# Two blocks on eight cores: the key products moved ahead of a_u and a_v, and nine ring places for the streamed weights

## The chip, the cores and the metric

One Trainium2 chip, all 8 NeuronCores, one program per core with the core's own inputs and no traffic between cores. A core has TensorE (PE), VectorE (DVE), ScalarE (ACT), GpSimd (POOL) and SyncE (SP); SyncE only issues DMAs here. The metric is the device time of the slowest core, in us. All values are f32; `float32r` marks operands of TensorE's faster f32 product.

## What is computed

The first block (conv, a chunked mLSTM, a pooling branch, attention to a memory, an output product) works on all 512 rows and gives x1. The second block is the one that the change touches:

```python
def second_block(x, w_in, b_in, ...):
    p = einsum('btd,de->bte', h, w_in) + b_in
    a_u, a_v, q, k, v, r, a_low, g_a, g_b = split(p)
    y_a = gelu(a_u) * spatial_mix(layer_norm(gelu(a_v)))          # 128-row chunks
    log_f = log_sigmoid(a_low @ w_gate2 + b_gate) / 16
    o = gla_chunked(q, k, v, log_f)                               # decayed linear attention
    y_b = rms(o) * norm_g * silu(r)
    m = sigmoid(g_a) * y_a + sigmoid(g_b) * y_b
    h = layer_norm(ALPHA * h + m @ w_out)
    f = square(relu(h @ w_ff1)) @ w_ff2
    return layer_norm(ALPHA * h + f)
```

x is [512, 1024]; w_in has columns for a_u, a_v, v, r, g_a, g_b (1024 each) and q, k (512 each); w_ff1 is [1024, 4096], w_ff2 [4096, 1024].

## The kernel before

Each core computes x1 for all the rows that its own 64 rows depend on. In the second block it makes the keys for all 512 rows and everything else for its own 64 rows only, so the weights are used once and a core's second block is a stream of weights through TensorE.

**The stream.** `own_list()` cuts the weights of the second block into 34 loads, in the order of their use: 0 k2, 1 q2, 2-3 a_u, 4-5 a_v, 6-7 g_a, 8-9 r, 10-11 g_b, 12-13 v2, 14-15 w_out2, 16-23 ff1, 24-33 ff2. Loads 0 to 29 have 2 MB each, the last four 1 MB. `load_own(i)` (L2548) issues load i on SyncE's queue into the ring place `place_of[i]` (L541), after a wait for the product that last used this place. The queue is in order: a load that waits holds up all loads behind it. A place is 16 KB of each partition. Places 0, 1 and 2 lie over the raw and split weights of the first block (`RAW`, `WH`, `WL`), places 3 and 4 over the left operands of its output products (`y_left`), place 5 over key weights, places 6 and 7 over the turned x1 (`act_t_hi`, `act_t_lo`) that the key products read, place 8 over y.

**What SyncE waits for.** Load 1 follows the last left operand (`x_lo`); loads 2 to 5 follow the last output product (`full(sp, ("wo", 0, 1))`); load 6 the split key weights, since it takes the place of load 0; loads 7 to 10 the products with a_u and a_v whose places they take. Loads from `LATE` = 11 on wait for the last key product (`full(sp, ("k2", H - 1))`), loads from `LAST_PLACE` = 17 on for the score-weighted x1 (`bt`).

**TensorE's order** is written out by hand from L1209 on: queries, the low-rank gate, one key product, gate logits, a_u, a_v, five key products, g_a, the scores against the past (`past_products`) and inside the own rows (`level_products`), r, the weighted x1, g_b, the mixer, v2, w_out2, ff1, ff2. `keys(h, m)` makes half m of the keys of head h, 24 matmuls in bank 2 + h. ScalarE adds the bias and moves a key bank to `k2`, applies softplus and the exponentials of the decays, and the gelu of a_u and a_v; VectorE makes the decays' arguments and products, the statistics of a_v and the low parts of x1.

**The output products** (`w_out_products`) come just before: eleven of 24 matmuls each, in the order of the code, on TensorE, with split weights in slots 0 to 3 of `WH` and `WL`. The ninth (M7) uses slot 1, the tenth stands in two halves around transposes of x1, the eleventh (M4) uses slot 0.

The few lines that set the ring:

```python
place_of = [0, 8, 1, 2, 3, 4, 0, 1, 2, 3, 4]
LATE = len(place_of)
place_of += [5, 6, 0, 1, 2, 3]
LAST_PLACE = len(place_of)
place_of += [(7, 4, 5, 6, 0, 1, 2, 3)[(i - LAST_PLACE) % 8] for i in range(LAST_PLACE, len(streams))]
```

Of the kernel before, what the change touches and what calls it, by code (L numbers as in the profile page):

```python
# [123 lines left out]
def two_blocks(nc, a, out, m_spill):  # L124
# [32 lines left out]
    def place(name, shape, dt=f32, size=4):  # L157

        n = int(np.prod(shape[1:])) * size
        t = at(name, shape, top[0], dt)  # L160
        top[0] += (n + 31) // 32 * 32
        return t


    RAW = [place(f"w_raw{i}", [P, 2048]) for i in range(2)]
    WH = [place(f"w_hi{i}", [P, 2048], f32r) for i in range(2)]
    WL = [place(f"w_lo{i}", [P, 2048], f32r) for i in range(2)]
    XS = top[0]
    top[0] += 32 * K1

# [102 lines left out]


    RING = [at(f"own_w{i}", [P, 4096], o) for i, o in
            enumerate((base, base + 16 * K1, base + 32 * K1, XS, XS + 16 * K1, A + 40 * K1, TURNED, TURNED + 16 * K1, A + 16 * K1))]

    X1O = at("x1_t_chunk", [P, KC, P], NARROW)
    KEY_W = [[at(f"k2_w{h}_{s}", [P, KC, P], A + (o + 4 * i) * K1, f32r) for i, s in enumerate(("hi", "lo"))]
# [56 lines left out]
    with ctx:  # L336
# [62 lines left out]
        def full(eng, key):  # L399

            b, u = turn[key]
            eng.wait_ge(bank_full[b], u + 1)
            return bank[b]

        def free(ins, key):

            ins.then_inc(bank_free[turn[key][0]], 1)

        def drained(eng, key):

            b, u = turn[key]
            eng.wait_ge(bank_free[b], u + 1)
# [125 lines left out]
            own_blocks.setdefault(name, []).append((i, k0 % KC))  # L538
            streams.append(a["w_own"][i][:, 0:(k1 - k0) * (c1 - c0)].rearrange("p (k c) -> p k c", k=k1 - k0))

        place_of = [0, 8, 1, 2, 3, 4, 0, 1, 2, 3, 4]  # L541
        LATE = len(place_of)
        place_of += [5, 6, 0, 1, 2, 3]
        LAST_PLACE = len(place_of)
        place_of += [(7, 4, 5, 6, 0, 1, 2, 3)[(i - LAST_PLACE) % 8] for i in range(LAST_PLACE, len(streams))]

        def loads_of(i):

# [47 lines left out]
        def _(pe):  # L596
# [426 lines left out]
            def rows_product(name, b, lhs, bias=None, onto=None, begin=False, end=None, between=None):  # L1023


                dst = onto or take(b, name)
                if bias is not None:
                    add_bias(dst, bias)
                fresh, end = begin or (bias is None and onto is None), end or (None if onto else name)
                for i, k0 in own_blocks[name]:  # L1030
                    w = own_w(i)
                    for kk in range(w.shape[1]):
                        k = k0 + kk
                        x = lhs(k)
                        for e in range(2):
                            last = pe.matmul(dst[half(e), :], x, w[:, kk, 512 * e:512 * e + 512], start=fresh and k == 0,  # L1036
                                             stop=bool(end) and k == KC - 1)
                    if end and k == KC - 1:
                        give_used(last, end, i)
                    else:  # L1040
                        used(last, i)
                        if between: between(dst)
# [59 lines left out]
            def mixer_values():  # L1102

                dst = [take(4 + i, ("a_v", i)) for i in range(2)]
                for i in range(2):
                    pick = BIAS_PICK[:, i, :].to_broadcast([LO + BIAS_ROWS, P])
                    pe.matmul(dst[i][:, :], pick, BIAS[:, :], start=True, stop=False)
                for g, k0 in own_blocks["a_v"]:
                    w = own_w(g)
                    for kk in range(w.shape[1]):  # L1110
                        k = k0 + kk
                        for i in range(2):
                            last = pe.matmul(dst[i][:, :], X1O[:, k, :], w[:, kk, 512 * i:512 * i + 512], start=False, stop=k == KC - 1)  # L1113
                            if k == KC - 1: give_used(last, ("a_v", i), g)
                    if k < KC - 1: used(last, g)
# [96 lines left out]
            drained(pe, "q2")  # L1212
            turn_own(Q_ROWS, 2, 7, "q_t")
            gate_logits()
            rows_product("a_u", 2, own_x, B_AU)
            mixer_values()
            keys(1, 1)
            for h in (2, 3):
                for m in range(2): keys(h, m)
            rows_product("g_a", 6, own_x, B_GA)  # L1220
            past_products()
            level_products()
            rows_product("r", 4, own_x, B_R)
            weighted_x1()
            pe.wait_ge(u_gated, 1)
# [27 lines left out]
        def _(act):  # L1253
# [361 lines left out]
            def keys(h):  # L1615

                b = full(act, ("k2", h))
                free(act.activation(K2[:, h, :], b[:, :], ACT.Identity, bias=col(C_B2 + 20 + h)), ("k2", h))
# [16 lines left out]
            free(act.activation(QO[:, :, :].rearrange("p (e j) t -> p e j t", e=2),  # L1635
                                b[:, 0:256].rearrange("p (j e t) -> p e j t", e=2, t=OWN), ACT.Copy), "q_t")
            logits_softplus()
            b = full(act, "a_u")
            ins = act.activation(AU[:, :], b[:, :], ACT.Gelu_apprx_tanh)
            free(ins, "a_u")  # L1640
            for i in range(2):
                b = full(act, ("a_v", i))
                if i == 0: act.wait_ge(x1_done, TT)
                free(act.activation(VH[:, 512 * i:512 * i + 512], b[:, :], ACT.Gelu_apprx_tanh), ("a_v", i))
            act.wait_ge(decay_arg, 2)
            act.activation(DECAY[:, :, :], DECAY[:, :, :], ACT.Exp, scale=1 / TEMP).then_inc(decay_exp, 1)
            keys(1)
            keys(2)
            keys(3)
            act.wait_ge(level_arg, 2 * LEVELS)  # L1650
# [2 lines left out]
            act.wait_ge(x1_done, TT)  # L1653
            for j in range(TT):
                act.activation(X1H[:, j, :], RES[:, j, :], ACT.Copy).then_inc(x1_rows_hi, 1)
            for j in range(TT):

                b, n = full(act, ("past", j // 2)), min(P, PAST - j * P)
                ins = act.activation(PT[0:n, j, :], b[0:n, 256 * (j % 2):256 * (j % 2) + 256], ACT.Copy, scale=EXISTS[0:n, 0, j:j + 1])
                if j % 2: free(ins, ("past", j // 2))  # L1660
# [38 lines left out]
        def _(dve):  # L1699
# [573 lines left out]
            dve.tensor_tensor(DECAY[:, :, 0:PAST], last.to_broadcast([P, H, PAST]), CUM[:, :, 0:PAST], ALU.subtract).then_inc(decay_arg, 1)  # L2273
            dve.tensor_tensor(DECAY[:, :, LAST], CUM[:, :, LAST], last.to_broadcast([P, H, OWN]), ALU.subtract).then_inc(decay_arg, 1)

            for i in range(2):
                drained(dve, ("a_v", i))
            for i in range(2):
                ins = dve.bn_stats(BN[:, i, :], VH[:, 512 * i:512 * i + 512])
            link(ins)  # L2280
            dve.bn_aggr(MV[:, :], BN[:, :, :].rearrange("p a b -> p (a b)")).then_inc(v_var, 1)

            for h in range(2): full(dve, ("k2", h))

            for l in range(LEVELS):
# [14 lines left out]
            for n, (to, src) in enumerate(((LEVEL_K, K2[:, :, LAST]), (LEVEL_Q, QO[:, :, :]))):  # L2300
                if n: dve.wait_ge(level_qk, n)
                dve.tensor_tensor(to[:, :, :, :], LEVEL_E[:, :, :, :], src.unsqueeze(1).to_broadcast([P, LEVELS, H, OWN]),
                                  ALU.mult).then_inc(level_qk, 1)
            dve.wait_ge(v_var, 1)
            dve.wait_ge(rstd_done, R_V)
            dve.tensor_scalar(VH[:, :], VH[:, :], MV[:, 0:1], RST[:, 0:1], ALU.subtract, ALU.mult).then_inc(vhat_done, 1)

            def x1_rows_lower(j):

                dve.wait_ge(x1_rows_hi, j + 1)  # L2310
                lower(X1L[:, j, :], RES[:, j, :], X1H[:, j, :]).then_inc(x1_rows_lo, 1)

            for j in range(TT - 1): x1_rows_lower(j)

            dve.wait_ge(k_decayed, 1)
            dve.wait_ge(q_decayed, 1)
# [165 lines left out]
        def _(sp):  # L2482
# [79 lines left out]

            sp.wait_ge(x_lo, len(WO_LEFT))
            load_own(1)
            full(sp, ("wo", 0, 1))
            for i in range(2, 6): load_own(i)
            sp.wait_ge(x1_done, TT)
            sp.dma_start(HALVES[:, :], a["c_halves"]).then_inc(own_in, 16)
            sp.dma_start(CAUSAL[:, :], a["c_causal"]).then_inc(own_in, 16)
# [106 lines left out]
```

## Time and profile before

| | us |
|---|---|
| median of 3 runs (551.79 to 553.09) | 552.28 |
| the profiled execution | 549.25 |
| its span, core 2 (cores: 535.6 to 547.4) | 547.4 |
| PE / PE weight loads / DVE / ACT / POOL busy | 522.0 / 384.1 / 309.6 / 226.6 / 35.4 |
| chain that ended last: PE, DMA, DVE | 80%, 15%, 2% |
| HBM read | 111.85 MB, 205 GB/s over the span |

Times in a trace count from the core's own first instruction. A DMA's own record is its issue on the queue; the time to its landing is given beside it. The DMA share is the mean busy share of the core's 16 DMA engines. A TensorE that waits for one load after another still has a high busy share over the whole span.

### The profile page before, as it was taken

How to read it: one execution, taken by the hardware profiler on the slowest of the kernel's cores; microseconds unless marked ns; L12 is line 12 of the kernel's file. 1: busy time of each engine (PE TensorE's matmuls, PEld its weight loads, DVE VectorE, ACT ScalarE, POOL GpSimd, SP SyncE). 2: the span in 40 equal slices, each digit the busy share in tenths (PEclk: the TensorE clock that was granted, in tenths of full speed). 3: DMA queues.
4: the chain of work that ended last, by engine and by line, in shares of the span. 5: the costliest groups of instructions: out<-in, count | busy, mean ns of one | idle time of the engine just before them, and what ended most of it. 6: DMA issues, size and time to landing. Idle time of an engine off the chain costs nothing.

```text
span 547.4 us, 6827 instructions; the slowest of 8 cores (535.6 to 547.4 us)
## 1 busy us (share of the span) xinstructions
PE 522.0 (95%) x2773; PEld 384.1 (70%) x2773; DVE 309.6 (57%) x441; ACT 226.6 (41%) x299; POOL 35.4 (6%) x62
## 2 busy tenths in 40 slices
PE   7899999999999999999999999999999999999664
PEld 6877888888888888888888888744966755433221
DVE  2569659787878876678889777433276132200002
ACT  4575746667653127554463463471453100010000
POOL 0025000000000010000001021000001002000000
PEclk9899999999999999999999999989999999999998
DMA  8897448452212222221586842999979999999991
GB/s 206 247 316 265 88 153 192 87 183 78 83 72 78 77 97 77 78 78 77 163 259 115 193 175 89 332 323 345 369 236 316 352 336 330 314 338 340 346 360 64
DMA packets 14143, 112.56 MB, mean 206 GB/s; under 512 B 2012, under 2 KB 2844, under 8 KB 5408
## 3 DMA queue, kind: packets, MB, share of 16 engines
q1 hardware_dynamic: 11952, 101.08, 53.9%
q0 software_dynamic: 1792, 10.76, 9.7%
q8 instruction: 22, 0.36, 0.3%
q10 hardware_dynamic: 368, 0.28, 0.2%
q14 instruction: 9, 0.07, 0.1%
HBM read 111.85 MB, written 0.27 MB: 205 GB/s over the span
## 4 chain that ended last, share of the span: by engine, by line
PE 80%; DMA 15%; DVE 2%; SPq 1%; issue 0%; ACT 0%; POOL 0%; POOLq 0%; DVEq 0%
PE bank L613 19%; PE bank L615 19%; PE bank L614 19%; DMA own_w<-in_w_own 11%; PE bank L1036 9%; DMA w_raw_vm<-in_w_blocks 3%; PE bank L1113 3%; PE bank L708 2%; DMA w_raw<-in_w_blocks 2%; PE bank L824 2%; PE bank L1182 1%; DVE w_lo L1710 1%; PE bank L1071 1%; PE bank L1196 1%; PE bank L1091 1%; PE bank L1080 1%
## 5 line engine op out<-in xcount | busy, mean ns | idle before, releaser
L613 PE MATMUL bank<-act_t_hi,w_hi 128*128 128x512 f32 x224 | 88.0, 393 | 0.0
L615 PE MATMUL bank<-act_t_hi,w_lo 128*128 128x512 f32 x224 | 87.3, 390 | 0.0
L614 PE MATMUL bank<-act_t_lo,w_hi 128*128 128x512 f32 x224 | 87.2, 389 | 0.0
L1710 DVE TENSOR_TENSOR w_lo<-w_raw,w_hi 128x2048 fp32r<-128x2048 f32 (+2 forms) x25 | 46.4, 1863 | 36.5 <-ACT w_hi L1272 23.7
L615 PEld LDWEIGHTS bank<-act_t_hi,w_lo 128*128 128x128 f32 x224 | 42.0, 188 | 8.9
L613 PEld LDWEIGHTS bank<-act_t_hi,w_hi 128*128 128x128 f32 x224 | 42.1, 188 | 8.5
L614 PEld LDWEIGHTS bank<-act_t_lo,w_hi 128*128 128x128 f32 x224 | 42.1, 188 | 8.4
L2374 DVE BATCH_NORM_STATS2 bn<-bank 128x6 f32<-128x512 f32 x2 | 1.4, 700 | 76.5 <-PE bank L1036 76.5
L1036 PE MATMUL bank<-own_w,hidden_t 128*64 128x512 f32 x128 | 29.5, 599 | 10.5 <-DMA own_w<-in_w_own 10.5
L1272 ACT ACTIVATE w_hi<-w_raw 128x2048 fp32r<-128x2048 f32 (+1 forms) x19 | 33.7, 1773 | 8.5 <-PE bank L615 6.9
L1036 PE MATMUL bank<-own_w,x_t_chunk 128*64 128x512 f32 x128 | 30.0, 625 | 0.0
L1036 PEld LDWEIGHTS bank<-own_w,hidden_t 128*64 128x64 f32 x128 | 8.8, 136 | 29.7 <-issue 17.0
L1036 PE MATMUL bank<-own_w,h_t 128*64 128x512 f32 x128 | 28.1, 594 | 0.5 <-DVE h_t L2390 0.5
L613 PE MATMUL bank<-w_hi,y_left_hi 128*128 128x512 f32 x72 | 28.3, 394 | 0.0
L615 PE MATMUL bank<-w_hi,y_left_lo 128*128 128x512 f32 x72 | 28.1, 390 | 0.0
L614 PE MATMUL bank<-w_lo,y_left_hi 128*128 128x512 f32 x72 | 28.0, 389 | 0.0
L1862 DVE SCALAR_TENSOR_TENSOR qk<-bank,vector_columns_sb,qk 128x511 f32<-128x511 f32 (+2 forms) x24 | 17.9, 747 | 8.2 <-ACT qk L1462 7.6
L1036 PEld LDWEIGHTS bank<-own_w,x_t_chunk 128*64 128x64 f32 x128 | 9.2, 143 | 18.3 <-issue 18.3
L1036 PEld LDWEIGHTS bank<-own_w,h_t 128*64 128x64 f32 x128 | 9.8, 137 | 16.8 <-issue 16.3
L1690 ACT ACTIVATE relu_rows<-bank 128x512 f32<-128x512 f32 x4 | 2.4, 598 | 42.6 <-PE bank L1036 42.6
L613 PE MATMUL bank<-act_t_hi,k_w_hi 128*128 128x256 f32 x64 | 18.6, 290 | 0.0
L1483 ACT ACTIVATE y_left_hi<-y 128x1024 fp32r<-128x1024 f32 x9 | 9.4, 1054 | 22.1 <-PE bank L615 16.7
(391 smaller groups left out, 1108.9 us busy)
## 6 DMA issues: line engine op xcount, KB each, us to landing
own_w<-in_w_own SPq DMA_DIRECT2D x30, 2048.0 KB, 21.5
w_raw<-in_w_blocks SPq DMA_DIRECT2D x19, 1024.0 KB, 5.1
w_vo_sums<-in_vo_quadrants POOLq DMA_DIRECT2D x4, 1024.0 KB, 8.5
w_out_sums<-in_wo_quadrants POOLq DMA_DIRECT2D x4, 1024.0 KB, 9.5
own_w<-in_w_own SPq DMA_DIRECT2D x4, 1024.0 KB, 34.3
w_vo_sums<-in_vo_quadrants SPq DMA_DIRECT2D x3, 1024.0 KB, 5.6
residual<-in_x SPq DMA_DIRECT2D x4, 512.0 KB, 12.9
w_out_sums<-in_wo_quadrants SPq DMA_DIRECT2D x2, 1024.0 KB, 8.8
```

Of the source, the lines that this page charges most:

```text
L613: pe.matmul(dst, lh, rh, start=start, stop=False, skip_group_check=onto)
L614: pe.matmul(dst, lh, rl, start=False, stop=False, skip_group_check=onto)
L615: return pe.matmul(dst, ll, rh, start=False, stop=stop, skip_group_check=onto)
L708: last = pe.transpose(dst[:, tile_of(i)], src(i), IDENT[:, :])
L824: last = pe.matmul(dst[:, c:c + P + 1], PP[h % 2][:, w:w + P], V[:, i, h, :], start=i == 0, stop=i == j)
L1036: last = pe.matmul(dst[half(e), :], x, w[:, kk, 512 * e:512 * e + 512], start=fresh and k == 0, stop=bool(end) and k == KC - 1)
L1071: last = pe.matmul(dst[0:2 * THIN, :], LOW_W[:, k, :], x[:, k, :], start=k == 0 and x is TH, stop=k == KC - 1 and x is TL)
L1113: last = pe.matmul(dst[i][:, :], X1O[:, k, :], w[:, kk, 512 * i:512 * i + 512], start=False, stop=k == KC - 1)
L1272: act.activation(WH[slot_of(n)][:, c0:w], raw_of(n)[:, c0:w], ACT.Copy).then_inc(w_hi, 1)
L1483: act.activation(wo_left(x)[0][:, :, :], wo_left_of(x), ACT.Copy).then_inc(x_hi, 1)
L1710: return dve.tensor_tensor(dst, src, hi.bitcast(f32), ALU.subtract)
L1862: ins = dve.scalar_tensor_tensor(QK[:, c, back:S], b[:, 0:S - back], col(C_CW + 8 * (3 - back) + c), QK[:, c, back:S], ALU.mult, ALU.add)
```

## The change

Five edits:

1. On TensorE the five key products behind a_v go directly behind the gate logits, ahead of a_u; g_a goes behind the level products.
2. ScalarE and VectorE follow that order: the key banks, the decay's exponentials and the high parts of x1 ahead of the gelus of a_u and a_v, and VectorE's statistics of a_v behind the level operands and the low parts of x1.
3. A tenth region of memory (place 9, over the residual and the low parts of x1) joins the ring; from load 17 on nine places are in rotation instead of eight.
4. The split weights of slots 1 and 0 change their addresses, so that place 1 lies wholly over slot 1 and place 2 over slot 0. Load 2 then waits for the output product with M7 only, and load 3 (now in place 3) for the tenth.
5. `LATE` falls from 11 to 7: load 7 is the first that waits for the last key product, and takes place 5.

```diff
-    WH = [place(f"w_hi{i}", [P, 2048], f32r) for i in range(2)]
-    WL = [place(f"w_lo{i}", [P, 2048], f32r) for i in range(2)]
+    WH, WL = [], []
+    for i in (1, 0):
+        WH.insert(0, place(f"w_hi{i}", [P, 2048], f32r))
+        WL.insert(0, place(f"w_lo{i}", [P, 2048], f32r))
...
-            enumerate((base, base + 16 * K1, base + 32 * K1, XS, XS + 16 * K1, A + 40 * K1, TURNED, TURNED + 16 * K1, A + 16 * K1))]
+            enumerate((base, base + 16 * K1, base + 32 * K1, XS, XS + 16 * K1, A + 40 * K1, TURNED, TURNED + 16 * K1, A + 16 * K1, A))]
...
-        place_of = [0, 8, 1, 2, 3, 4, 0, 1, 2, 3, 4]
+        place_of = [0, 8, 1, 3, 2, 4, 0]
         LATE = len(place_of)
-        place_of += [5, 6, 0, 1, 2, 3]
+        place_of += [5, 6, 1, 3, 2, 4, 0, 5, 6, 1]
         LAST_PLACE = len(place_of)
-        place_of += [(7, 4, 5, 6, 0, 1, 2, 3)[(i - LAST_PLACE) % 8] for i in range(LAST_PLACE, len(streams))]
+        place_of += [(7, 9, 3, 2, 4, 0, 5, 6, 1)[(i - LAST_PLACE) % 9] for i in range(LAST_PLACE, len(streams))]
...
             gate_logits()
-            rows_product("a_u", 2, own_x, B_AU)
-            mixer_values()
             keys(1, 1)
             for h in (2, 3):
                 for m in range(2): keys(h, m)
-            rows_product("g_a", 6, own_x, B_GA)
+            rows_product("a_u", 2, own_x, B_AU)
+            mixer_values()
             past_products()
             level_products()
+            rows_product("g_a", 6, own_x, B_GA)
...
             load_own(1)
+            sp.wait_ge(*wo_done[M7])
+            load_own(2)
+            full(sp, ("wo", 6, 1))
+            load_own(3)
             full(sp, ("wo", 0, 1))
-            for i in range(2, 6): load_own(i)
+            for i in range(4, 6): load_own(i)
```

On SyncE's queue, from load 2 on, before. The number of a ring buffer less 163 is its place (own_w_163 is place 0, own_w_168 place 5):

```order
L2551 DMA own_w_164<-in_w_own 128x4096 [waits bank_full1]
L2551 DMA own_w_165<-in_w_own 128x4096
L2551 DMA own_w_166<-in_w_own 128x4096
L2551 DMA own_w_167<-in_w_own 128x4096
L2568 DMA mean_of_halves<-in_c_halves 128x128 [waits x1_done]
L2569 DMA causal_to_own<-in_c_causal 128x64
L2570 DMA level_masks<-in_c_level_masks 64x448
L2551 DMA own_w_163<-in_w_own 128x4096 [waits k2_w_lo]
L2551 DMA own_w_164<-in_w_own 128x4096 [waits own_w_used]
L2551 DMA own_w_165<-in_w_own 128x4096 [waits bank_full2]
L2551 DMA own_w_166<-in_w_own 128x4096 [waits own_w_used]
L2551 DMA own_w_167<-in_w_own 128x4096 [waits bank_full5]
```

The same stretch of the queue in the changed kernel:

```order
L2551 DMA own_w_164<-in_w_own 128x4096 [waits vo_first_product]
L2551 DMA own_w_166<-in_w_own 128x4096 [waits bank_full7]
L2551 DMA own_w_165<-in_w_own 128x4096 [waits bank_full1]
L2551 DMA own_w_167<-in_w_own 128x4096
L2572 DMA mean_of_halves<-in_c_halves 128x128 [waits x1_done]
L2573 DMA causal_to_own<-in_c_causal 128x64
L2574 DMA level_masks<-in_c_level_masks 64x448
L2551 DMA own_w_163<-in_w_own 128x4096 [waits k2_w_lo]
L2551 DMA own_w_168<-in_w_own 128x4096 [waits bank_full5]
L2551 DMA own_w_169<-in_w_own 128x4096
L2551 DMA own_w_164<-in_w_own 128x4096 [waits own_w_used]
L2551 DMA own_w_166<-in_w_own 128x4096 [waits bank_full2]
```

Loads 2 and 3 have waits of their own, ahead of that for bank 1. Behind load 6 (own_w_163) stood four loads that wait for a_u and a_v; now load 7 waits for bank 5, the last key product, and the loads into a_u's places stand behind it.

On TensorE, behind the gate logits (gate_w_twice), before:

```order
L1080 MATMUL bank<-a_low_t_parts,gate_w_twice 128x512 [waits bank_free7]
L1021 MATMUL bank<-bias_rows_hi_lo,half_picks 128x512 [waits bank_free2]
L1036 MATMUL bank<-own_w_164,x_t_chunk 64x512 [waits own_w_loaded1]
L1036 MATMUL bank<-own_w_164,x_t_chunk 64x512 x7
L1036 MATMUL bank<-own_w_165,x_t_chunk 64x512 [waits own_w_loaded2]
L1036 MATMUL bank<-own_w_165,x_t_chunk 64x512 x7
L1107 MATMUL bank<-bias_rows_hi_lo,row_pick 128x512 [waits bank_free5,bank_free4]
```

And in the changed kernel, the end of the five key products and what follows them:

```order
L617 MATMUL bank<-act_t_hi,k_w_lo 128x256
L1023 MATMUL bank<-bias_rows_hi_lo,half_picks 128x512 [waits bank_free2]
L1038 MATMUL bank<-own_w_164,x_t_chunk 64x512 [waits own_w_loaded1]
L1038 MATMUL bank<-own_w_164,x_t_chunk 64x512 x7
L1038 MATMUL bank<-own_w_166,x_t_chunk 64x512 [waits own_w_loaded3]
L1038 MATMUL bank<-own_w_166,x_t_chunk 64x512 x7
L1109 MATMUL bank<-bias_rows_hi_lo,row_pick 128x512 [waits bank_free5,bank_free4]
L1109 MATMUL bank<-bias_rows_hi_lo,row_pick 128x512
```

Between the gate logits and a_u there are now 120 matmuls of key products (act_t with k_w); a_v follows a_u as before, with the waits for banks 4 and 5 that ScalarE frees of the keys of heads 2 and 3.

## Rows read from the trace of the kernel before

**Rows 1.** All cores: us from first to last instruction, mean granted TensorE clock.

```profile
core 1: 536.5 us, clock 0.992
core 2: 547.4 us, clock 0.989
```

**Rows 2.** Chain that ended last, core 2, from 480 us: start us, us, what.

```profile
507.10 31.35 DMA own_w<-in_w_own
```

**Rows 3.** Waits of PE, core 2, 480 to 548 us: us in total, times, longest.

```profile
PE bank L1036 <- DMA own_w<-in_w_own: 10.5, 8, 3.2
```

**Rows 4.** Stretches of core 2; the last columns are PEclk, DMA share, GB/s.

```profile
332.00:340.00 8.00, 8.00 (x45) 6.89 (x44) 5.69 (x9) 2.39 (x5) 0.74 (x2) 1.00 0.01 1
...
398.00:402.00 4.00, 4.00 (x23) 2.01 (x23) 1.93 (x1) 2.85 (x3) 0.00 (x0) 1.00 0.26 66
...
402.00:534.00 132.00, 120.86 (x748) 62.27 (x746) 29.63 (x49) 18.57 (x30) 5.54 (x11) 1.00 1.00 337
```

**Rows 5.** Chain that ended last, core 2, 326 to 480 us.

```profile
332.62 0.87 PE bank L708 x8
...
361.42 8.71 PE bank L1036 x32
...
399.54 7.02 PE bank L1036 x32
```

**Rows 6.** Timeline of SyncE's queue, core 2: start us, us, engine, line, what.

```profile
339.00 3.00 SPq L2551 DMA_DIRECT2D own_w<-in_w_own  x4
...
351.55 0.33 SPq L2551 DMA_DIRECT2D own_w<-in_w_own  x1
...
366.74 0.33 SPq L2551 DMA_DIRECT2D own_w<-in_w_own  x1
...
399.15 0.81 SPq L2551 DMA_DIRECT2D own_w<-in_w_own  x2
```

**Rows 7.** Issue and landing of loads 1, 7, 10, 11 on core 2, in this order.

```profile
DMA to landing us min/median/max: 7.7/7.7/7.7
...
DMA to landing us min/median/max: 15.7/15.7/15.7
...
L2551 SPq DMA_DIRECT2D own_w<-in_w_own x1: 328/328/328, 384.8 to 384.8; - x1
...
DMA to landing us min/median/max: 14.0/14.0/14.0
...
DMA to landing us min/median/max: 10.8/10.8/10.8
```

**Rows 8.** Timeline of PE on core 2, where a_u, the keys and g_a begin.

```profile
360.93 0.49 PE L1021 MATMUL bank<-bias_rows_hi_lo,half_picks 48*128 48x512 f32 x1
...
384.16 0.68 PE L613 MATMUL bank<-act_t_hi,k_w_hi 128*128 128x256 f32 x1
...
399.05 0.49 PE L1021 MATMUL bank<-bias_rows_hi_lo,half_picks 48*128 48x512 f32 x1
```

**Rows 9.** A stretch of core 2; the third column from the end is PEclk.

```profile
363.00:365.00 2.00, 2.00 (x7) 0.52 (x6) 0.00 (x0) 1.99 (x4) 0.00 (x0) 0.50 1.01 328
```

**Rows 10.** Issue to landing of load 11 on cores 0 and 3, in this order.

```profile
DMA to landing us min/median/max: 9.6/9.6/9.6
...
DMA to landing us min/median/max: 7.9/7.9/7.9
```

**Rows 11.** Timelines of DVE and ACT, core 2.

```profile
374.46 0.42 DVE L2274 TENSOR_TENSOR decay<-cum_log_f 128x256 f32<-128x256 f32 x1
...
386.68 1.92 ACT L1646 ACTIVATE decay<-decay 128x2048 f32<-128x2048 f32 x1
```

**Rows 12.** Stretches of core 1, with the columns of rows 4.

```profile
336.00:344.00 8.00, 8.00 (x64) 5.76 (x64) 4.62 (x6) 4.43 (x8) 0.00 (x0) 1.00 1.01 430
...
352.00:384.00 32.00, 32.00 (x129) 16.42 (x128) 13.16 (x24) 16.13 (x21) 0.74 (x2) 0.95 1.00 326
...
388.00:393.00 5.00, 5.00 (x38) 4.06 (x39) 0.33 (x1) 1.25 (x2) 0.00 (x0) 1.00 0.28 79
```

More of the change, by code:

```diff
@@ L1637, in _ @@
             logits_softplus()
[L1638 to L1644, printed above, removed]
+            keys(1)
             act.wait_ge(decay_arg, 2)
             act.activation(DECAY[:, :, :], DECAY[:, :, :], ACT.Exp, scale=1 / TEMP).then_inc(decay_exp, 1)
-            keys(1)
             keys(2)
@@ L1655, in _ @@
                 act.activation(X1H[:, j, :], RES[:, j, :], ACT.Copy).then_inc(x1_rows_hi, 1)
+            b = full(act, "a_u")
+            ins = act.activation(AU[:, :], b[:, :], ACT.Gelu_apprx_tanh)
+            free(ins, "a_u")
+            for i in range(2):
+                b = full(act, ("a_v", i))
+                free(act.activation(VH[:, 512 * i:512 * i + 512], b[:, :], ACT.Gelu_apprx_tanh), ("a_v", i))
             for j in range(TT):
@@ L2274, in _ @@
             dve.tensor_tensor(DECAY[:, :, LAST], CUM[:, :, LAST], last.to_broadcast([P, H, OWN]), ALU.subtract).then_inc(decay_arg, 1)
[L2276 to L2281, printed above, removed]
             for h in range(2): full(dve, ("k2", h))
@@ L2303, in _ @@
                                   ALU.mult).then_inc(level_qk, 1)
-            dve.wait_ge(v_var, 1)
-            dve.wait_ge(rstd_done, R_V)
-            dve.tensor_scalar(VH[:, :], VH[:, :], MV[:, 0:1], RST[:, 0:1], ALU.subtract, ALU.mult).then_inc(vhat_done, 1)
             def x1_rows_lower(j):
@@ L2313, in _ @@
             for j in range(TT - 1): x1_rows_lower(j)
+            for i in range(2):
+                drained(dve, ("a_v", i))
+            for i in range(2):
+                ins = dve.bn_stats(BN[:, i, :], VH[:, 512 * i:512 * i + 512])
+            link(ins)
+            dve.bn_aggr(MV[:, :], BN[:, :, :].rearrange("p a b -> p (a b)")).then_inc(v_var, 1)
+            dve.wait_ge(v_var, 1)
+            dve.wait_ge(rstd_done, R_V)
+            dve.tensor_scalar(VH[:, :], VH[:, :], MV[:, 0:1], RST[:, 0:1], ALU.subtract, ALU.mult).then_inc(vhat_done, 1)
             dve.wait_ge(k_decayed, 1)
```

## The prediction

> **What bounds the kernel now.** I read the cores' spans first. Of two neighbouring cores one runs ahead and the other sets the time: core 1 ends at 536.5 us, core 2 at 547.4 us [rows 1]. Then the chain that ended last: its last long piece is a transfer of own_w [rows 2]. This last load is issued at 507.10 and lands 31.35 us later, at 538.5; the span ends 8.9 us behind it. TensorE waits 10.5 us for such loads in the last 68 us [rows 3].
>
> So the end is the landing of load 33 plus 8.9 us, and TensorE has some 10 us to spare. What counts is when the stream of loads has work, how fast it runs, and where it stands still.
>
> Core 2's stretches answer that [rows 4]. Their last two columns are the DMA share and GB/s. From 332 to 340 us core 2 moves 1 GB/s: load 1 has landed, and loads 2 to 5 wait for the last output product. From 398 to 402 us it moves 66 GB/s: load 10 has landed, and load 11 waits for the last key product. From 402 to 534 us the share is 1.00, at 337 GB/s. There a ring place is always freed while older loads are still under way. A ninth place gives such a stream nothing to do that it hasn't already: I price that edit at nothing, hidden behind the queued loads.
>
> **The change, part by part.** All on core 2; loads are numbered as in the code.
>
> *Two early loads.* TensorE's tenth output product stands in two halves around eight transposes of 0.87 us and ends at 332.6 us [rows 5]. A half is 12 matmuls at some 0.23 us, 2.8 us; so the product with M7 ahead of it ends at 332.6 - 5.6 - 0.9 = 326.1 us. Loads 2 and 3 are issued then, 13 and 6.5 us earlier than at 339.00 [rows 6]. They fill the first hole. The products with a_u and a_v don't wait for loads now, so that alone gives nothing: it is a gain only if what comes behind moves up too.
>
> *What comes behind doesn't.* Load 6 still waits for the key weights, until 351.55 [rows 6]. From load 1's landing, just ahead of 332 us [rows 4], loads 2 to 6 are five transfers of 6.2 us; the stream has run dry near 363 us. Before, load 7 followed at 366.74 and landed at 382.4 [rows 6, 7], and 8 to 10 as a_u and a_v freed their places. Now load 7 waits for the last key product.
>
> *When that is.* The keys move to where a_u starts, 360.93 us; before, these five products took from 384.16 to 399.05, 14.9 us [rows 8]. Add the clock: a_u's 32 matmuls took 8.71 us where g_a's, the same in form, took 7.02 [rows 5], since the clock stood at 0.50, its level of 1.2 GHz, around 363 to 365 us [rows 9]. What TensorE did before that fall is unchanged, so the keys now pay these 1.7 us. Load 7 is issued at 360.9 + 14.9 + 1.7 = 377.5 us, 10.8 later than now. The stream is empty from 363 to 377.5: a hole of some 14 us takes the place of those at 332 to 340 and at 398 to 402.
>
> *The restart.* Issued into an empty queue, load 1 took 7.7 us and load 11 10.8 [rows 7]; on cores 0 and 3 load 11 took 9.6 and 7.9 [rows 10]. I take 9.4, the mean of the three for load 11, which like load 7 is issued with another right behind it; 7.7 and 10.8 are the ends. Load 7 lands at 386.9.
>
> *Loads 8 to 11.* Their places come free by 393 us at the latest (load 8's with load 7's, a_u's two, a_v's first), ahead of the stream. Each has 2.1 MB, 6.2 us at 337 GB/s; as some small transfers share the way I take 6.3. Load 11 lands at 386.9 + 25.2 = 412.1 us. Before, it landed at 399.15 + 10.8 = 410.0 [rows 6, 7]. **The stream is 2.1 us late.** The ends of this sum: without the fall of the clock, with the quick restart and with 5.4 us a load, the pace of loads 8 to 10 before (load 10 landed at 384.8 + 14.0, 16.4 us behind load 7 [rows 7]), it is 375.8 + 7.7 + 21.6 = 405.1, 4.9 us early. With 10.8 and 6.4 (the 326 GB/s of rows 12) it is 413.9, 3.9 us late.
>
> *From load 11 on* both kernels have a full queue and equal bytes, so the difference stays. The other engines add nothing. TensorE's work is the same in another order. On ScalarE the decay's exponential now stands ahead of the drains of key banks 4 and 5, which a_v needs near 386 us: its argument is ready at 374.9, it takes 1.92 us [rows 11], and with a table load and two drains it is over by 380. VectorE's statistics of a_v now stand ahead of the level masks; g_a and r, 7.02 us each, cover them.
>
> **The pair.** Why 6.3 us and not 5.4? Neighbours are some 8 us apart: core 1 has its second hole at 388 to 393 us, core 2 at 398 to 402 [rows 4, 12]. Core 1, ahead, runs at 430 GB/s while its neighbour is in its first hole, and at 326 when both are at work [rows 12]. A hole in one core is one third lent and two thirds lost. Before, the holes of a pair hardly overlap. Now they are 14 us long and 8 apart: for 6 us neither core moves anything, and when core 2 restarts, its neighbour is streaming again.
>
> The Trainium skill (HBM Reference, Specifications (TRN2)) has the two cores of a pair share one domain's bandwidth, 425 GB/s for a core alone and about 358 for each of two. The 430 of the trace agrees, the 326 lies below. An estimate from that page's 358 is 5.9 us a load and 23.4 for the four, which would leave the stream 0.3 us late, the outcome of rival 1.
>
> **The rivals.**
> 1. *The hole only changes its place.* If the restart takes 7.9 us, as on core 3, and loads 8 to 11 run at the 6.2 us of 337 GB/s, load 11 lands at 410.2: +0.2, 549.5 us by the profiled run and 552.5 by the median. For it: core 2, the slowest, has the longest restart of those shown, so it loses most by the old hole. Against it: core 0 restarts in 9.6 us at present and stands to lose more by the change.
> 2. *Faster: the pair is out of step.* If loads 8 to 10 keep their 5.4 us, lent by the neighbour's hole, and only the hole at 398 us goes: 377.5 + 7.9 + 16.2 + 6.2 = 407.8, 2.2 us early, 547.0 us, a median of 550.1. It decides where the four loads behind the restart take under 23 us together. Against it: by 377 us the neighbour, 8 us ahead, is streaming.
> 3. *A bank or the level operands hold TensorE.* It would have to wait over the 10.5 us of rows 3 before the end moves, and the ScalarE sum leaves 6 us of slack before it waits at all. Its price is under 1 us; it is within the forecast's upper end.
>
> **How the numbers follow.** The profiled execution took 549.25 us with a span of 547.4. Core 2's stream is 2.1 us late; as core 0 restarts sooner at present and so loses more, I add 0.3 for a run in which such a core is the slowest: 2.4 us, 551.7 us for that execution. It lay 3 us below the median of 552.28, over which it is 554.7 us. Chances: forecast 0.68, rival 1 0.20, rival 2 0.12. A measurement of this kernel tells some 0.2% (1.1 us) from no change, so these are slower, same and faster. The range, 549.9 to 557.3 us, takes in both rivals and the late end of the sum with a further 1.1 us for the cores that lose more; the early end, which needs all three terms at their best, stays out.
>
> **What would show it.** Loads 2 and 3 issued near 326 and 333 us, load 7 near 377.5; a DMA share near 0 from 363 to 378 us and no hole near 400; load 11 landing near 412; a share of 1.00 from 385 us on, the last load landing near 541 us; TensorE's waits for own_w in the last 70 us up from 10.5 by about 2. The forecast falls if the last key product ends before 375 us, if the four loads behind the restart take under 23, or if the loads behind load 11 run faster than before: then the depth of the queue counts after all.

## The result, and the profile after

The changed kernel takes 555.75 us (median of 17 runs, 553.78 to 558.15), the kernel before 553.06 on the same chip (17 runs, 550.66 to 555.30). The ratio is 1.0048, with a 95% interval of 1.0031 to 1.0064: slower by some 2.7 us, where 2.4 were forecast. A second comparison, r1 below, gives 1.0057 [1.0038, 1.0076]. Some executions of every kernel fall into a slower state with a lower granted clock on the cores of a die, and the medians and ratios in this document are over the others.

The profiled execution took 555.19 us. Its cores, which answer to [rows 1]:

```profile
core 0: 542.0 us, clock 0.995
core 1: 551.3 us, clock 0.991
core 2: 553.4 us, clock 0.982
core 3: 542.6 us, clock 0.987
core 4: 552.5 us, clock 0.985
core 5: 544.6 us, clock 0.989
core 6: 542.9 us, clock 0.989
core 7: 551.7 us, clock 0.984
```

Core 2 is again the last. In this execution it reaches load 0 at 309.69 us, where it did so at 307.67 before, ahead of anything that the change touches; so I compare times counted from load 0's issue. Who leads varies from one execution to the next, but among the cores 0 and 1, 2 and 3, 4 and 5, 6 and 7 it is one of the two each time.

The chain that ended last, core 2 (start us, us, what), for [rows 2], and TensorE's waits behind 486 us, for [rows 3]:

```profile
507.37 37.06 DMA own_w<-in_w_own
544.43 0.04 issue
544.48 1.96 PE bank L1038 x8
```

```profile
PE bank L1038 <- DMA own_w<-in_w_own: 12.0, 8, 2.6
```

The last load is issued 197.7 us behind load 0, before 199.4: its place comes free no later. But it now needs 37.06 us to land, not 31.35. The span ends 9.0 us after the landing, as it did, and TensorE waits 1.5 us longer for loads (2 were forecast). So the stream of loads still sets the end, and the loss lies in it.

Stretches of core 2; the last columns are PEclk, DMA share, GB/s, as in [rows 4]:

```profile
332.00:340.00 8.00, 8.00 (x41) 6.65 (x40) 6.75 (x13) 2.48 (x5) 0.00 (x0) 1.00 0.99 314
...
369.00:380.00 11.00, 11.00 (x93) 11.00 (x93) 9.35 (x18) 7.16 (x9) 0.00 (x0) 0.99 0.00 0
385.00:399.00 14.00, 14.00 (x42) 5.68 (x37) 5.73 (x5) 3.34 (x4) 0.00 (x0) 1.00 0.99 328
402.00:534.00 132.00, 120.08 (x735) 62.18 (x733) 24.05 (x45) 16.54 (x28) 6.30 (x13) 0.99 1.00 334
```

The first hole is filled (314 GB/s where there was 1), the one ahead of load 11 is gone, and a new one, longer than 11 us, stands around 369 to 380, with nothing in it. TensorE is busy through all of it: it makes keys, which need no load.

SyncE's issue of loads 3 and 7, for [rows 6], and what their landing took, for [rows 7]:

```profile
334.67 0.33 SPq L2551 DMA_DIRECT2D own_w<-in_w_own  x1
...
380.61 0.33 SPq L2551 DMA_DIRECT2D own_w<-in_w_own  x1
```

```profile
L2551 SPq DMA_DIRECT2D own_w<-in_w_own x1: 328/328/328, 334.7 to 334.7; - x1
...
DMA to landing us min/median/max: 15.3/15.3/15.3
...
L2551 SPq DMA_DIRECT2D own_w<-in_w_own x1: 328/328/328, 380.6 to 380.6; - x1
...
DMA to landing us min/median/max: 10.1/10.1/10.1
...
L2551 SPq DMA_DIRECT2D own_w<-in_w_own x1: 328/328/328, 395.8 to 395.8; - x1
...
DMA to landing us min/median/max: 21.9/21.9/21.9
```

The last of these is load 11: issued at 395.77, before the restarted stream has got to it, it lands at 417.6.

**The clock.** Where it stands at 0.50 in the stretches of core 2 (columns as above):

```profile
362.30:369.00 6.70, 6.70 (x28) 5.54 (x27) 1.35 (x2) 5.70 (x9) 0.00 (x0) 0.50 0.57 237
369.00:376.00 7.00, 7.00 (x60) 7.00 (x60) 5.50 (x5) 4.66 (x7) 0.00 (x0) 0.99 0.00 0
```

and the same fall in TensorE's timeline, in the middle of a key product, with a_u behind the last one:

```profile
368.53 0.41 PE L617 MATMUL bank<-act_t_hi,k_w_lo 128*128 128x256 f32 x1
...
369.27 0.28 PE L615 MATMUL bank<-act_t_hi,k_w_hi 128*128 128x256 f32 x1
...
380.51 0.49 PE L1023 MATMUL bank<-bias_rows_hi_lo,half_picks 48*128 48x512 f32 x1
```

A key matmul follows the last one by 0.21 us at 1.2 GHz and by 0.12 us at 2.4 GHz. The gate logits ahead of the keys and some 25 key matmuls pay the fall here. Core 0 shows no fall between 340 and 370 us in this execution and issues load 7 67.9 us behind load 0; five others do so at 69.4, cores 2 and 6 at 70.9. These are steps of 1.5 us: the fall lasts 3.4 us on cores 1, 3, 4, 5 and 7 and 6.8 us on cores 2 and 6.

**The pair.** Core 3 is 9.0 us ahead of core 2 (load 0 at 300.7). Its stretches:

```profile
360.00:369.00 9.00, 9.00 (x77) 9.00 (x76) 8.08 (x13) 5.21 (x8) 0.00 (x0) 1.00 0.00 0
373.00:385.00 12.00, 12.00 (x40) 4.73 (x37) 7.36 (x7) 4.97 (x6) 0.00 (x0) 1.00 1.02 433
387.00:399.00 12.00, 12.00 (x103) 8.75 (x103) 4.73 (x8) 2.86 (x6) 0.74 (x2) 1.00 1.01 321
```

Core 3 comes out of its hole while core 2 stands in the middle of its own, and streams alone at 433 GB/s; once core 2 is back, at 383, the two run at 321 and 328. The leading core restarts alone, at 433 GB/s, and the trailing one beside a busy neighbour, at 328. From load 7's issue to load 11's landing core 3 needs 32.8 us (370.1 to 402.9), core 2 37.0. The Trainium skill (HBM Reference, Specifications (TRN2)) puts a core alone at 425 GB/s and each of two at about 358; the first agrees with the 433, the second lies above what is seen here, and these rows decide.

### The profile page after: what moved, and what is told of

Its sections match the earlier page's. It is cut to its first block, busy times and chain, and to the rows that moved or that the text cites. A ratio compares the mean times of both kernels' runs of the same rounds, so it can differ in the third digit from the quotient of the medians.

```text
span 553.4 us, 6826 instructions; the slowest of 8 cores (542.0 to 553.4 us)
## 1 busy us (share of the span) xinstructions
PE 523.6 (95%) x2773; PEld 386.4 (70%) x2773; DVE 309.8 (56%) x441; ACT 226.5 (41%) x299; POOL 35.4 (6%) x62
## 4 chain that ended last, share of the span: by engine, by line
PE 78%; DMA 18%; SPq 1%; DVE 1%; ACT 0%; issue 0%; POOLq 0%; POOL 0%; DVEq 0%
PE bank L615 19%; PE bank L617 19%; PE bank L616 19%; DMA own_w<-in_w_own 13%; PE bank L1038 7%; DMA w_raw_vm<-in_w_blocks 3%; PE bank L1115 3%; PE bank L710 2%; DMA w_raw<-in_w_blocks 2%; PE bank L826 2%; PE bank L1184 1%; SPq L2493 1%; DVE w_lo L1711 1%; PE bank L1082 1%; PE bank L1073 1%; PE bank L1093 1%
## 5 line engine op out<-in xcount | busy, mean ns | idle before, releaser
L1038 PE MATMUL bank<-own_w,hidden_t 128*64 128x512 f32 x128 | 30.9, 625 | 12.0 <-DMA own_w<-in_w_own 12.0
L1038 PE MATMUL bank<-own_w,x_t_chunk 128*64 128x512 f32 x128 | 28.3, 595 | 0.0
L616 PE MATMUL bank<-act_t_lo,k_w_hi 128*128 128x256 f32 x64 | 19.2, 300 | 0.0
## 6 DMA issues: line engine op xcount, KB each, us to landing
w_out_sums<-in_wo_quadrants POOLq DMA_DIRECT2D x4, 1024.0 KB, 10.1
```

The source lines that it names most:

```text
L616: pe.matmul(dst, lh, rl, start=False, stop=False, skip_group_check=onto)
```

## The experiments

For each kernel this table gives the mean over the eight cores of one profiled execution, in us behind load 0's issue, from the issue and landing of each load on each core. "Idle" adds up the idle time of the DMA engines, (1 - DMA share) times the length, between load 0's issue and load 33's landing. The last column is the median less that of the kernel before on the same chip.

| kernel | load 6 lands | load 7 issued | load 7 lands | load 11 lands | load 33 lands | idle | median less before |
|---|---|---|---|---|---|---|---|
| before, first profile | 67.0 | 59.0 | 73.5 | 100.7 | 228.0 | 23.9 | |
| before, second (r10) | 67.3 | 59.2 | 73.8 | 100.9 | 231.0 | 23.7 | |
| changed | 57.4 | 69.6 | 79.3 | 104.8 | 233.0 | 25.8 | +2.7 |
| changed, second (r1) | 57.4 | 69.4 | 79.2 | 105.3 | 234.0 | 25.6 | +2.9 |
| r2 no early loads | 66.2 | 68.5 | 77.9 | 103.4 | 232.7 | 25.3 | +3.2 |
| r3 eight places | 57.3 | 69.6 | 79.8 | 105.8 | 233.3 | 25.2 | +2.6 |
| r4 early loads alone | 57.3 | 59.0 | 68.0 | 100.5 | 229.8 | 24.2 | +0.2 |
| r7 place 5 sooner | 57.8 | 66.2 | 75.9 | 101.7 | 231.5 | 21.7 | +0.1 |
| r8 keys at once | 58.4 | 54.6 | 64.7 | 96.7 | 230.8 | 22.7 | -0.5 |
| r9 stream kept full | 58.0 | 54.6 | 64.5 | 95.7 | 226.5 | 19.4 | -4.4 |

The medians follow the idle column to within 2.2 us (r7 is the worst case), and load 11's landing only to within 3.6 us (r8), both taken from the mean of the two profiles of before. By this it is the sum of all holes that counts, wherever they stand.

### r1: the changed kernel again

> The changed kernel once more, on the chip and beside the runs of before that the next three kernels share. My theory (the stream of loads sets the end; the hole at 363 to 378 us costs more than the two old holes): 1.003 to 1.007 times before, as measured. Its profile: load 7 issued about 71 us behind load 0, load 11 landing 3 to 6 us later behind load 0 than in the kernel before (102.3 us on core 2).

556.34 us against 553.45 (27 runs), ratio 1.0057 [1.0038, 1.0076]. It anchors r2 to r4, of the same chip.

### r2: the changed kernel without its early loads

```
@@ SyncE, behind load_own(1)
-            sp.wait_ge(*wo_done[M7])
-            load_own(2)
-            full(sp, ("wo", 6, 1))
-            load_own(3)
             full(sp, ("wo", 0, 1))
-            for i in range(4, 6): load_own(i)
+            for i in range(2, 6): load_own(i)
```

> The changed kernel, but loads 2 to 5 all wait for the last output product, as before. Theory (the early loads only fill a hole ahead of a longer one): the same time as the changed kernel, within 1 us, some 1.005 of before. Rival (the early loads bring something, or cost something by meeting the load of the queries' weights): this kernel is 2 us slower, or 2 us faster, than the changed one.

556.61 us, ratio 1.0057 [1.0034, 1.0080], as r1. Load 6 lands 8.8 us later (66.2). Load 7 is issued 1 us sooner, since only two cores meet the fall of the clock in this profile (seven and five in those of the changed kernel), and load 11 lands 1.4 to 1.9 us sooner. The idle sum hardly moves (25.3 against 25.8 and 25.6): two loads that come sooner in front of a hole only make the hole longer.

### r3: the changed kernel with eight places

```
-        place_of += [(7, 9, 3, 2, 4, 0, 5, 6, 1)[(i - LAST_PLACE) % 9] ...
+        place_of += [(7, 3, 2, 4, 0, 5, 6, 1)[(i - LAST_PLACE) % 8] ...
```

> The changed kernel with eight places in rotation from load 17 on in place of nine. Theory (the queue is full from load 11 on, a further place gives it nothing): the same time as the changed kernel within 1 us. Rival (the depth of the queue counts): over 1 us slower than the changed kernel.

556.03 us, ratio 1.0046 [1.0029, 1.0062], beside the 1.0057 of r1: no difference that these intervals show. Behind load 11 the queue is full with eight places too: a DMA share of 1.00 from 402 to 534 us, at 332 GB/s, on its slowest core, 1.

### r4: the early loads alone, in the kernel before

```
-    WH = [place(f"w_hi{i}", [P, 2048], f32r) for i in range(2)]
-    WL = [place(f"w_lo{i}", [P, 2048], f32r) for i in range(2)]
+    WH, WL = [], []
+    for i in (1, 0):
+        WH.insert(0, place(f"w_hi{i}", [P, 2048], f32r))
+        WL.insert(0, place(f"w_lo{i}", [P, 2048], f32r))
...
-        place_of = [0, 8, 1, 2, 3, 4, 0, 1, 2, 3, 4]
+        place_of = [0, 8, 1, 3, 2, 4, 0, 1, 3, 2, 4]
...
@@ SyncE, behind load_own(1)
+            sp.wait_ge(*wo_done[M7])
+            load_own(2)
+            full(sp, ("wo", 6, 1))
+            load_own(3)
             full(sp, ("wo", 0, 1))
-            for i in range(2, 6): load_own(i)
+            for i in range(4, 6): load_own(i)
```

> The kernel before with the early loads alone: split weights at their new addresses, loads 2 and 3 behind the ninth and the tenth output product, TensorE's order and LATE = 11 as before. Theory: loads 7 to 11 still wait for a_u, a_v and the last key product, so the first hole only moves to where load 7 waits: 0 to 1 us faster than before. Rival (the two early loads are worth their 13 us head start): 2 us faster or more.

553.70 us, ratio 0.9998 [0.9977, 1.0018]. Loads 6 and 7 land 10 and 6 us sooner than before, and load 11, which waits for the last key product as it did, lands where it was. Its stretches on core 2, with DMA share and GB/s last, show where the gain went, the second hole:

```profile
332.00:340.00 8.00, 8.00 (x45) 6.75 (x44) 7.66 (x14) 2.17 (x4) 0.00 (x0) 1.00 1.01 306
398.00:412.00 14.00, 14.00 (x90) 8.82 (x89) 8.42 (x7) 5.85 (x7) 0.00 (x0) 1.00 0.54 164
```

### r5 and r6: the kernel before and the changed kernel with a light stream

These two leave out the second half of each load from load 7 on, and so of the weights in it.

```
@@ ring(i): loads 7 to 33 are half as long
             _, k, c = streams[i].shape
+            k //= 2 if i >= 7 else 1
@@ the products read the half that is there twice
-                    for kk in range(w.shape[1]):
+                    for kk in range(streams[i].shape[1]):
...
-                    ... w[:, kk, 512 * e:512 * e + 512] ...
+                    ... w[:, kk % w.shape[1], 512 * e:512 * e + 512] ...
@@ load_own(i)
-                sp.dma_start(ring(i), streams[i])
+                sp.dma_start(ring(i), streams[i][:, 0:ring(i).shape[1], :])
```

> The kernel before, with loads 7 to 33 half as long (their first half only; the products read it twice, so TensorE's work is unchanged and the result is not the reference's). Theory: TensorE no longer waits for own_w in ff2, so the time falls by the 10.5 us of those waits, to some 0.981 of before, and the stream's holes cost nothing any more.

> The changed kernel with loads 7 to 33 half as long in the same way. Theory (the change costs through the stream alone): the same time as the kernel before with half loads, within 1 us. Rival (the new order costs TensorE, ScalarE or VectorE time of its own): 2 to 3 us slower than the kernel before with half loads, as without the cut.

541.29 us, ratio 0.9756 [0.9728, 0.9784], and 540.34 us, ratio 0.9739 [0.9712, 0.9766]. With little to load the changed kernel is as quick as the one before. The last 132 us of the stream, in r5 (core 7) and in r6 (core 5), with DMA share and GB/s last:

```profile
402.00:534.00 132.00, 129.23 (x796) 66.39 (x794) 32.44 (x51) 21.41 (x32) 5.56 (x11) 1.00 0.53 176
```

```profile
402.00:534.00 132.00, 128.44 (x786) 65.26 (x784) 25.87 (x51) 16.77 (x28) 6.56 (x15) 1.00 0.51 168
```

So the new order costs nothing by itself; the 2.7 us need the full stream. Both gain 12 to 13 us, and TensorE waits for no load behind 402 us in either. The waits of [rows 3] are 10.5 us of that; where the other 2 come from isn't shown.

### r7: the hole cut by 3 us

In the changed kernel the keys of heads 2 and 3, which free place 5 with the key weights of head 3, go ahead of the second half of head 1, and load 7 waits for them alone. ScalarE's drains of the key banks follow that order.

```
@@ TensorE
-            keys(1, 1)
             for h in (2, 3):
                 for m in range(2): keys(h, m)
+            keys(1, 1)
@@ SyncE
             full(sp, ("k2", H - 1))
-            for i in range(LATE, LAST_PLACE): load_own(i)
+            load_own(LATE)
+            full(sp, ("k2", 1))
+            for i in range(LATE + 1, LAST_PLACE): load_own(i)
```

> The changed kernel, but the keys of heads 2 and 3 come ahead of the second half of head 1, and load 7 waits only for head 3, 3 us sooner; load 8 waits for the last key product. Theory: the hole is 3 us shorter and the time 2 to 3 us below the changed kernel's, about equal to before. Rival (the hole is not what costs): the time of the changed kernel.

553.47 us, ratio 0.9994 [0.9976, 1.0013]. Load 7 is issued 3.3 us sooner than in the two profiles of the changed kernel (2.9 by the edit, the rest as fewer cores meet the clock's fall), and the loss falls from 2.7 us to 0.1. Its issue on the slowest core, 7, where load 0 is issued at 311.47 in this execution, and the end of the hole ahead of it:

```profile
376.48 0.33 SPq L2551 DMA_DIRECT2D own_w<-in_w_own  x1
```

```profile
374.00:377.00 3.00, 3.00 (x27) 3.00 (x26) 2.87 (x3) 0.92 (x1) 0.00 (x0) 1.00 0.00 0
```

Nothing else of the change was undone, and r7's idle sum lies 4 us below that of the changed kernel. So it is the hole's length that decides.

### r8: all keys directly behind the queries

```
@@ TensorE
             queries()
-            a_low()
+            for h in (2, 3):
+                for m in range(2): keys(h, m)
             keys(0, 1)
+            keys(1, 1)
+            a_low()
@@ SyncE
             full(sp, ("k2", H - 1))
-            for i in range(LATE, LAST_PLACE): load_own(i)
+            load_own(LATE)
+            full(sp, "low")
+            for i in range(LATE + 1, LAST_PLACE): load_own(i)
```

ScalarE's drains follow the same order.

> The changed kernel with the keys of heads 2, 3, 0, 1 directly behind the queries, ahead of the low-rank gate and its logits. Load 7 goes out at 362 us, as the stream runs dry, load 8 at 372 behind the low-rank gate product. Theory: no long hole is left; 4 to 6 us below the changed kernel, 2 to 3 us (0.995) below before. Rival: the decays, whose logits now come 15 us later, make TensorE wait at the past products; then at most half of that is gained.

552.89 us, ratio 0.9990 [0.9972, 1.0008]: a smaller gain than expected. Load 7 is issued before the stream runs dry, and load 11 lands 4 us sooner than before, but the last load doesn't. Two new holes follow, on core 5 at 380 to 386 and 409 to 419 us:

```profile
380.00:386.00 6.00, 6.00 (x29) 2.01 (x26) 0.85 (x1) 5.96 (x10) 0.00 (x0) 1.00 0.35 122
409.00:419.00 10.00, 10.00 (x67) 4.89 (x66) 7.29 (x7) 1.06 (x1) 1.73 (x3) 0.93 0.32 105
```

The loads that end them are loads 9 and 13:

```profile
382.37 0.33 SPq L2549 DMA_DIRECT2D own_w<-in_w_own  x1
...
415.68 0.33 SPq L2549 DMA_DIRECT2D own_w<-in_w_own  x1
```

Load 9 takes place 1, which the first half of a_u reads; load 13 takes place 0, which g_a reads, and g_a stands behind the scores, at which TensorE waits for the gelu of a_u:

```profile
PE bank L1128 <- ACT u_gelu_rows L1650: 1.6, 1, 1.6
```

No wait for the decays, the rival's reason, shows there. So the hole was moved on a second time, from load 7 to the next loads whose places are read late: by the table's idle sum all holes together are only 1.1 us shorter than before (22.7 against 23.8).

### r9: the stream kept full

From r8: a_u goes ahead of the gate's low rank and its gelu ahead of the copies of x1; g_a goes ahead of the scores; loads 7 to 9 don't wait for the gate; and the places come in another order. Load 8 now takes place 1 and load 9 place 3, which a_u reads (so load 9 does wait for a_u's second half, other than the expectation has it), and load 10 place 6.

```
-        place_of += [5, 6, 1, 3, 2, 4, 0, 5, 6, 1]
+        place_of += [5, 1, 3, 6, 2, 4, 0, 5, 1, 3]
...
@@ TensorE
+            rows_product("a_u", 2, own_x, B_AU)
             a_low()
...
-            rows_product("a_u", 2, own_x, B_AU)
             mixer_values()
+            rows_product("g_a", 6, own_x, B_GA)
             past_products()
             level_products()
-            rows_product("g_a", 6, own_x, B_GA)
@@ SyncE
-            load_own(LATE)
+            for i in range(LATE, LATE + 3): load_own(i)
             full(sp, "low")
-            for i in range(LATE + 1, LAST_PLACE): load_own(i)
+            for i in range(LATE + 3, LAST_PLACE): load_own(i)
```

> The kernel of r8 (keys of all heads directly behind the queries, load 7 behind head 3's) with its two new holes mended: a_u stands ahead of a_low and its gelu ahead of the copies of x1 on ScalarE, loads 7 to 9 are issued behind head 3's keys and the later ones behind a_low, and the places rotate so that load 9 no longer waits for a_u's second half and load 12 not for the level products. Theory (holes in the stream set the time): load 7 is issued some 54 us behind load 0, load 11 lands some 12 us sooner than in the kernel before, 89 to 91 us behind load 0 against 101, a part of it is lost again at one place that the level products' operands free late, and the end comes 5 to 9 us sooner than in the kernel before: a ratio of 0.984 to 0.991. TensorE's waits for own_w near the end fall by as much, and no more than the 10.5 us that they sum to can be won. Rival (the stream's work behind load 11 is what counts, or a place or the level operands hold it again): load 11 may land sooner but the last load doesn't, ratio 0.997 or more.

549.18 us, ratio 0.9924 [0.9902, 0.9945]: 4.4 us less than the kernel before, the quickest of all, though below the 5 to 9 that I gave. TensorE's waits for loads in the tail, on its slowest core, 6:

```profile
PE bank L1038 <- DMA own_w<-in_w_own: 4.2, 4, 1.8
```

and what is left of the holes:

```profile
374.00:379.00 5.00, 5.00 (x26) 1.60 (x24) 0.00 (x0) 0.00 (x0) 0.00 (x0) 1.00 0.51 154
398.00:402.00 4.00, 4.00 (x11) 1.77 (x10) 3.87 (x4) 0.59 (x1) 0.00 (x0) 1.00 0.32 102
```

Load 8 is issued only at 376.23, in the very moment when load 7 lands, and load 11 at 398.93, 1 us behind the landing of load 10. The places of loads 8 and 11 are those that a_u's and a_v's first halves read, so a_u and a_v free them a little too late. Load 11 lands at 95.7 and not near 90; that these two gaps are the whole reason was not tested.

### r10: a second profile of the kernel before

> The kernel before, unchanged, for a second profile of it, since the first lay 3 us below the median of its runs. Theory: behind load 0 the stream keeps its places: load 7 issued at 58 to 60 us, load 11 landing at 100 to 102 us, and the 3 us are lost in the long stretch with a full queue, so that the last load lands at 229 to 231 us behind load 0 and the span is near 551. Rival: the 3 us lie in the stretch of the two holes (load 11 landing at 103 us or later), and then the forecast was made against an unusual start.

Load 11 lands at 100.9 us behind load 0, as in the first profile, and load 33 at 231.0, 3.0 later. The two stretches of its slowest core, 6, and the same two of core 2 of the changed kernel, cut at load 11's and load 33's landing:

```profile
310.90:411.90 101.00, 101.00 (x534) 70.18 (x532) 52.58 (x70) 45.94 (x62) 5.10 (x11) 0.98 0.79 269
411.90:542.00 130.10, 119.66 (x721) 60.26 (x720) 22.88 (x43) 15.27 (x26) 5.52 (x11) 0.97 0.97 326
```

```profile
309.70:417.60 107.90, 107.90 (x606) 76.89 (x607) 61.87 (x77) 49.40 (x67) 6.83 (x14) 0.97 0.77 255
417.60:544.40 126.80, 113.50 (x649) 55.48 (x645) 13.67 (x34) 11.70 (x21) 3.83 (x8) 0.99 0.97 332
```

So the means of loads 6 to 11 repeat to 0.3 us, and the mean of load 33 differs by 3.0 us, lost in the stretch with a full queue. On the slowest cores, which set the time, it is another stretch: core 6 of r10 reaches load 0 at 310.85, 3.2 us later than core 2 did at 307.67, and its load 33 lands 231.2 us behind that, against 230.8. So one profile of each kernel doesn't tell where 3 us lie. In r10 the last load takes 32.7 us on core 6, where the first profile had 31.35.

## Why the prediction was right, and where its steps were not

**What bounds it: held.** The slowest core's end is the landing of load 33 plus 9 us, in every profile with the full stream. r5 and r6 show that the change costs nothing once the stream is light, and r9 that a fuller stream moves the end down: 4.4 us, with TensorE's waits in the tail at 4.2 us on its slowest core, where core 2 had 10.5.

**Early loads: held.** Loads 2 and 3 are issued 18.6 and 25.0 us behind load 0; the prediction's 326.1 and 6.5 us later are 18.4 and 25. They are worth nothing alone (r4) and nothing in the changed kernel (r2).

**The ninth place: held.** r3.

**Load 7's issue: held in the mean over the cores.** Forecast 69.8 us behind load 0, measured 69.6 over the eight cores, 70.9 on core 2, for which the sum was made. There the last gate logits meet the clock's fall too, so the keys begin 0.5 us later than taken (363.46 - 309.69, against 360.93 - 307.67), and they last 17.1 us, not 16.6. The 1.7 us were the price of one fall on core 2 of the first profile; in the changed kernel the fall costs a core nothing, 1.5 us or 3.0 us.

**When the stream runs dry: off.** I gave 363 us, 55 behind load 0; core 2's load 6 lands at 58.8. Load 1 now shares the way with load 2 and lands later. It costs nothing, since a wait for load 7 follows in any case.

**The holes compared: the sum behind it was too coarse.** The prediction put one hole of 14 us in the place of two of 8 and 4. In the second of these load 11 was issued 0.4 us behind load 10's landing (399.15 and 398.8 in [rows 6] and [rows 7]). Counted as stretches of over 0.3 us without a packet, mean over the cores and two profiles of each kernel, the old holes have 8.3 and 1.8 us and the new one 13.2. The new hole is 3 us longer than both old ones together, and that is near what the change costs.

**The restart and loads 8 to 11: terms too small.** 9.4 us forecast for the restart, 10.1 on core 2 (9.7 over the eight cores), and the four loads behind it 27.0 us (390.7 to 417.6), not 25.2. Together with load 7's issue, load 11 lands 107.9 us behind load 0 on core 2, not at 104.4: 5.6 us later than in the first profile, where I had 2.1.

**"From load 11 on the difference stays": not on core 2, and open in general.** On core 2 5.6 us late at load 11 are 3.9 at load 33 (234.7 against 230.8). Over all cores and two profiles of each kernel it is 4.2 us at load 11 (105.0 against 100.8) and 4.0 at load 33 (233.5 against 229.5). On the trailing core of each pair, which sets the time, 5.7 us become 4.5, on the leading one 2.8 become 3.6. As two profiles of one kernel differ by 3.0 us in this stretch, neither a give-back nor its absence is shown. The medians differ by 2.7 and 2.9 us, less than the profiles' load 33; that stays open too. Part of load 11's lateness is no loss: by the stretches above the changed kernel has moved 27.5 MB at that landing (255 GB/s for 107.9 us), the one before 27.2 MB. The 0.3 MB, 1 us at 330 GB/s, are on the queue of the weights (26.3 MB against 26.0, mean over the cores and two profiles), where the loads behind load 11 are further on; the other queues carry the same.

So the mechanism of the forecast held, and its number was luck in part: 2.4 us came near 2.7 with a sum for load 11 that was 3.5 us too small on core 2 (2.1 against 5.6) and with no give-back behind it.

**The pair: right in kind, wrong in its members.** I took core 1 for the neighbour that shares with core 2. The way the cores lead and trail shows pairs of 0 and 1, 2 and 3, and so on. Core 3's rows say what the prediction said of core 1: the holes overlap, and core 2 restarts into a busy neighbour. But for some 3 us neither moves anything (core 2 from 368, core 3 until 371), not for 6.

**The rivals.** The second (loads 8 to 10 keep 5.4 us) falls: they take 6.7 us each on core 2 (390.7 to 410.9), and the four loads up to load 11 take 6.5 each over all cores in the second profile (105.3 - 79.2, by four). The third falls as well: between 340 and 480 us TensorE waits 0.5 us at most at any one place, as before. The decay's exponential is over at 379.4, 69.7 us behind load 0, ahead of the last keys. The first (no change) lies outside the interval of 1.0031 to 1.0064; r7 shows that 3 us less of hole would have made it true.

## What to carry to other kernels

Where a stream of loads sets the end, count each stretch in which its queue has nothing to issue, and follow every load to the last reader of its place: moving readers forward, or loads, only helps if the next load's place comes free before the stream runs dry (r4, r8). Compare the sums of all holes before and after, by the time in which no packet moves: 13.2 us in one hole cost more here than 8.3 and 1.8 in two. A deeper ring adds nothing to a queue that is already full (r3). Count from a mark ahead of the change rather than from the span's start, and take a second profile of the old kernel before sharing out a difference of half a per cent.

## What the runs showed that I had not expected

- A core alone moves 433 GB/s and each of a pair 321 to 328; which of the two gets the good side of a hole depends on who leads, by 5 to 11 us in the two profiles of each kernel, and that changes from one execution to the next.
- The first load after a hole costs 8.6 to 11.2 us for 2 MB in the changed kernel's first profile, 8.6 to 9.1 on the four leading cores and 10.1 to 11.2 on the trailing ones, where a load in a full stream follows the last by 6.4 to 6.5 (load 11's landing to load 33's, over the eight cores).
- In one and the same execution TensorE's clock falls to 1.2 GHz for 6.8 us on core 2, just ahead of and in the first keys, and not at all in this stage on core 0.
